# The opening's modulation blocks: all eight summed on VectorE instead of five, in a four-stage fp32 kernel

### What does this kernel compute?

```python
cond = jax.nn.silu(c)                       # (1, 1024)
mod = cond @ ada_w[l] + ada_b[l]            # ada_w[l]: 1024 x 3072
shift, scale, gate = jnp.split(mod, 3, axis=-1)
h = x * (1.0 + scale[:, None, :]) + shift[:, None, :]
proj = h @ w_in                             # then split into u, v, z_a, x_b, z_b
```

### Which lines change?

All eight blocks are formed by VectorE's sum; the one-column matmuls on `ada_first` are gone. VectorE no longer adds its two accumulators: TensorE adds them in PSUM, with four column sums of ones in place of two. The constant products become 18 before the columns of block 0 (begun as soon as `cols` has landed) and 8 behind them. Columns of block k+1 are always taken in the middle of block k's values. VectorE's order is now: sum of block 0, low parts of block 0, sum of block 1, and then as before. Two waits of the loads (blocks 6 and 7 of `ada_first` lie where blocks 0 and 1 or `ada_raw` are) go by `open_acc` instead of `first_full`.

```diff
--- before.py
+++ after.py
@@ -73,8 +73,6 @@
 NMAT = _m
 
 
-DIRECT = (0, 1, 2)
-SUMMED = tuple(k for k in range(8) if k not in DIRECT)
 FIRST = 3
 GROUPS = ((0,), (1,), (2, 3, 4, 5), (6, 7, 8, 9), (10, 11))
 GROUP_OF = {u: g for g, units in enumerate(GROUPS) for u in units}
@@ -950,7 +948,7 @@
             def open_ada(k):
 
                 if k >= DC - 2:
-                    sp.wait_ge(first_full, k - (DC - 2) + 1)
+                    sp.wait_ge(open_acc, k - (DC - 2) + 1)
                 src = adat[0:2 * SEC, :, P * k:P * k + P].rearrange("i p d -> p i d")
                 sp.dma_start(ada_first[k][:].rearrange("p e i d -> p (e i) d"), src).then_inc(ada_first_landed[k], 16)
 
@@ -1010,7 +1008,7 @@
                     if q >= 2 * SEC + 2:
                         sp.wait_ge(ada_done, pieces_summed(q - 1))
                     elif q == 2 * SEC:
-                        sp.wait_ge(open_acc, len(SUMMED))
+                        sp.wait_ge(open_acc, DC)
                     units, i = piece_at[q]
                     w = len(units)
                     n = P // w
@@ -1073,18 +1071,13 @@
             def open_columns(k):
 
                 bk = 7 - k % 2
-                if k in DIRECT:
-                    pe.wait_ge(ada_first_landed[k], 16)
-                    for e in range(2):
-                        for i in range(SEC):
-                            ins = pe.matmul(bank[:, bk, e:e + 1], ada_first[k][:, e, i, :], cond[:, i:i + 1],
-                                            start=i == 0, stop=i == SEC - 1, skip_group_check=True)
-                else:
-                    pe.wait_ge(const_in, 16)
-                    pe.wait_ge(open_acc, SUMMED.index(k) + 1)
-                    for e in range(2):
-                        ins = pe.matmul(bank[:, bk, e:e + 1], acc[:, k % 2, P * e:P * e + P], ones[:, 0:1],
-                                        start=True, stop=True)
+                pe.wait_ge(const_in, 16)
+                pe.wait_ge(open_acc, k + 1)
+                for e in range(2):
+                    for i in range(2):
+                        a = 2 * P * i + P * e
+                        ins = pe.matmul(bank[:, bk, e:e + 1], acc[:, k % 2, a:a + P], ones[:, 0:1],
+                                        start=i == 0, stop=i == 1, skip_group_check=True)
                 ins.then_inc(first_full, 1)
 
             def open_values(k):
@@ -1093,7 +1086,7 @@
                 pe.wait_ge(h_lo_done, k + 1)
                 pe.wait_ge(open_lo, 2 * k + 1)
                 for b in range(NB):
-                    if b == 2 and k + 1 in SUMMED:
+                    if b == 2 and k + 1 < DC:
                         open_columns(k + 1)
                     blk = slice(b * P, (b + 1) * P)
                     ins = mm3(bank[:, b, :], h_hi[:, k, blk], h_lo[:, k, blk], w_hi[bf][:, w], w_lo[bf][:, w],
@@ -1117,16 +1110,12 @@
             def opening():
 
                 pe.wait_ge(cols_in, 16)
-                keep_busy(3)
-                pe.wait_ge(cond_done, 1)
+                keep_busy(18)
                 open_columns(0)
-                keep_busy(4)
-                open_columns(1)
+                keep_busy(8)
                 for k in range(DC):
                     open_values(k)
                     open_u(k)
-                    if k + 2 in DIRECT:
-                        open_columns(k + 2)
                     if k == DC - 2:
                         pe.wait_ge(ws_done, 1)
                         pe.matmul(bank[:, 7, :], ones, ws[:].rearrange("p h t -> p (h t)"), start=True,
@@ -2299,7 +2288,7 @@
 
                 even, odd = acc[:, k % 2, 0:2 * P], acc[:, k % 2, 2 * P:4 * P]
                 dve.wait_ge(ada_first_landed[k], 16)
-                if k - 2 in SUMMED:
+                if k >= 2:
                     dve.wait_ge(first_full, k - 1)
                 for i in range(SEC):
                     to = (odd if i % 2 else even).rearrange("p (e d) -> p e d", e=2)
@@ -2308,8 +2297,9 @@
                         ins = dve.tensor_scalar(to, src, c, None, ALU.mult)
                     else:
                         ins = dve.scalar_tensor_tensor(to, src, c, to, ALU.mult, ALU.add)
-                    link(ins, int(i < SEC - 1))
-                dve.tensor_tensor(even, even, odd, ALU.add).then_inc(open_acc, 1)
+                    if i < SEC - 1:
+                        link(ins, 1)
+                ins.then_inc(open_acc, 1)
 
             def open_low(k):
 
@@ -2331,8 +2321,11 @@
                     for e in range(w):
                         for i in range(w):
                             dve.tensor_copy(dst[n * e:n * e + n, :, i], src[n * i:n * i + n, :]).then_inc(cond_spread, 1)
-                for k in range(DC):
-                    if k + 1 in SUMMED:
+                open_piece(0)
+                open_low(0)
+                open_piece(1)
+                for k in range(1, DC):
+                    if k + 1 < DC:
                         open_piece(k + 1)
                     open_low(k)
 
```

### What does the profiler show before the change?

How to read it: one execution, slowest core, us unless ns; L and a number is a source line. 1 busy time by engine, 2 the same in 40 slices (tenths; PEclk the granted TensorE clock), 3 DMA queues, 4 the chain that set the end, 5 groups by cost and what they waited for, 6 DMA issues and landing times.

```text
span 1318.4 us, 17815 instructions
## 1 busy us (share of the span) xinstructions
PE 1296.2 (98%) x6722; PEld 1103.1 (84%) x6722; DVE 942.1 (71%) x1456; ACT 590.4 (45%) x926; POOL 347.6 (26%) x254
## 2 busy tenths in 40 slices
PE   8999999999999999999999999999999999999997
PEld 7788888778897888888888878888888988888887
DVE  3776655886687658888678888777785577776663
ACT  2532322221254347566422586653452477734441
POOL 0000210055620005656434221122115322221122
PEclk9999999999999999999999999999999999999999
DMA  9747666446726720111244211213523111212111
GB/s 290 224 149 210 187 198 200 142 142 194 229 68 175 212 88 25 41 44 58 83 120 149 113 64 65 90 56 111 158 91 119 65 64 64 94 57 74 65 64 64
DMA packets 54724, 155.16 MB, mean 118 GB/s; under 512 B 7152, under 2 KB 30832, under 8 KB 44016
## 3 DMA queue, kind: packets, MB, share of 16 engines
q1 hardware_dynamic: 54640, 154.04, 37.8%
HBM read 151.92 MB, written 2.10 MB: 117 GB/s over the span
## 4 chain that ended last, share of the span: by engine, by line
PE 84%; DVE 8%; issue 4%; ACT 2%; POOL 1%; DMA 1%; SPq 0%; DVEq 0%; POOLq 0%; ACTq 0%
PE bank L1054 23%; PE bank L1056 23%; PE bank L1055 23%; PE bank L1439 2%; PE bank L1424 1%; PE bank L1080 1%; PE bank L1443 1%; PE bank L1312 1%; DVE keep L2609 1%; PE bank L1615 1%; ACT w_hi L1662 1%; PE bank L1640 1%; PE bank L1642 1%; PE bank L1412 1%; PE bank L1411 1%
## 5 line engine op out<-in xcount | busy, mean ns | idle before, releaser
L1054 PE MATMUL bank<-h_lo,w_hi 128*128 128x512 f32 (+1 forms) x1048 | 401.2, 383 | 3.1 <-DVE w_lo L2007 2.3
L1056 PE MATMUL bank<-h_hi,w_hi 128*128 128x512 f32 (+1 forms) x1048 | 396.3, 378 | 0.0
L1055 PE MATMUL bank<-h_hi,w_lo 128*128 128x512 f32 (+1 forms) x1048 | 396.0, 378 | 0.0
L2007 DVE TENSOR_TENSOR w_lo<-w_raw,w_hi 128x2048 fp32r<-128x2048 f32 (+2 forms) x88 | 199.8, 2271 | 75.2 <-ACT w_hi L1662 74.5
L1054 PEld LDWEIGHTS bank<-h_lo,w_hi 128*128 128x128 f32 x1048 | 197.2, 188 | 40.0 <-DVE w_lo L2007 2.5
L1056 PEld LDWEIGHTS bank<-h_hi,w_hi 128*128 128x128 f32 x1048 | 197.1, 188 | 37.2
L1055 PEld LDWEIGHTS bank<-h_hi,w_lo 128*128 128x128 f32 x1048 | 197.3, 188 | 35.9 <-issue 0.5
L1662 ACT ACTIVATE w_hi<-w_raw 128x2048 fp32r<-128x2048 f32 (+2 forms) x87 | 159.1, 1829 | 90.6 <-PE bank L1056 85.1
L2035 DVE SCALAR_TENSOR_TENSOR acc<-ada_raw,cond_four,acc 128x1024 f32<-128x1024 f32 x62 | 88.5, 1428 | 3.3
L1790 ACT ACTIVATE tmp<-bank 128x512 f32<-128x512 f32 x48 | 28.5, 596 | 79.6 <-PE bank L1056 78.4
L2609 DVE TENSOR_TENSOR_SCAN keep<-keep,rmats 128x127 f32<-128x127 f32 (+2 forms) x64 | 57.8, 942 | 1.0
(11 more groups left out here) (369 smaller groups left out, 2680.9 us busy)
## 6 DMA issues: line engine op xcount, KB each, us to landing
w_raw<-wt SPq DMA_DIRECT2D x78, 1024.0 KB, 5.3
ada_raw<-adat SPq DMA_DIRECT2D x256, 128.0 KB, 2.9
ada_first<-adat SPq DMA_DIRECT2D x8, 1024.0 KB, 7.9
ada_raw<-adat SPq DMA_DIRECT2D x32, 256.0 KB, 5.5
w_raw<-wt SPq DMA_DIRECT2D x8, 640.0 KB, 4.0
spare_raw<-wt SPq DMA_DIRECT2D x3, 1024.0 KB, 5.1
x<-xt SPq DMA_DIRECT2D x8, 256.0 KB, 8.0
w_raw<-wt SPq DMA_DIRECT2D x16, 128.0 KB, 4.1
```

The source lines that it names most:

```text
L1054: pe.matmul(dst, ah, bl, start=start, stop=False, skip_group_check=True)
L1055: pe.matmul(dst, al, bh, start=False, stop=False, skip_group_check=True)
L1056: return pe.matmul(dst, ah, bh, start=False, stop=stop, skip_group_check=True)
L2007: dve.tensor_tensor(w_lo[wb[T]][:, 0:n], w_raw[wb[T]][:, 0:n], f(w_hi[wb[T]][:, 0:n]), ALU.subtract).then_inc(w_lo_done, 1)
```

### How fast was the old version?

| | |
|---|---|
| runs, us | 1317.13, 1322.27, 7397.71 (median 1322.27) |
| profiled execution, us | 1320.33 |
| its span, us | 1318.4 |
| busy in the span | PE 98%, PEld 84%, DVE 71%, ACT 45%, POOL 26% |
| chain that ended last | PE 84%, DVE 8%, issue 4%, ACT 2% |
| DMA, first two of 40 slices of 33 us | 290 and 224 GB/s |
| mean granted TensorE clock | 0.997 |

### What was predicted before the run?

TensorE was taken to bound the kernel, busy 98% of the span. First product near 14.5 us, plus 43 us of blocks, 1.1 and 2 us, ends the opening at 60.6, 8 us earlier: 1320 less 8 is 1312 us, range 1304 to 1319.

### Faster or slower?

Change in run time: -0.5%.

The changed kernel takes 1314.05 us (median of 10 runs, 1312.18 to 1315.78), the kernel before 1319.92 us (10 runs, the one of 7397.71 among them): 5.9 us or 0.5% less, ratio 0.995 with a 95% interval of 0.9935 to 0.9964.

The account below looks back on a forecast made before the run.

Parts of the forecast that it names:

- The first product 9.3 us earlier, at about 14.5 us: Start of the opening: column sums stand at 11.7 us instead of 14.4, then 2.8 us to the first real product.
- VectorE's eight steps: Block 0's modulation sum on VectorE: first loads there at 7.41 us, then about 3.3 us for the steps.
- 5.4 us a block, 1.0 us of it column sums: All eight blocks on TensorE: 18 matmuls of about 0.245 us plus about 1.0 us column sums each, 43 us.
- the product of ones: TensorE in the opening: 1.1 us added to the 43 us of the eight blocks.
- 2 us for waits at blocks 1 and 2: Opening: VectorE keeps up at some 4.6 us a block, but blocks 1 and 2 come late behind sums and loads.
- loads allow it: End of the opening: DMA share falls to 0.46 at 50 to 55 us; last block's data stand by about 52.5 us.
- The end of the opening 8 us earlier: First product behind the opening: at 60.6 us instead of 68.6.
- All of it carried to the end: Behind the opening: any lead or lag of TensorE's queue lasts to the end, so 1320 less 8 is 1312 us.
- The low clock as the way to lose: Opening: waits for VectorE's sums keep TensorE at low clock, 8 to 9 us a block, near 1340 us; over 2% slower: 0.02.

### Why was the prediction right?

**The main cause.** The forecast was 1312 us, with a range of 1304 to 1319, from an opening (the first 70 us) that would end 8 us earlier. The kernel took 1314.05 us instead of 1319.92, 5.9 us less, and in the traces its opening ends 6.8 us earlier. The cause is that the one-column matmuls that formed the modulation of blocks 0, 1 and 2 left TensorE's queue: 6.96, 6.83 and 3.63 us of them, 17.4 us in all, the first two ahead of the first real product. With those sums moved to VectorE, but its accumulators added and the constant products counted as before, the kernel took 1314.42 us against 1320.37, the same gain as with the whole change. This is the step the prediction built on, and it held. Only 6.8 of the 17.4 us show, because TensorE waits for the new chain in their place: the first product came 8.3 us earlier, and from there to the end of the opening it took 46.3 us instead of 44.8, though the third group had stood in the 44.8.

**The first product 9.3 us earlier, at about 14.5 us.** It came at 15.35 us, 8.3 earlier. VectorE's eight steps were done at 10.38 us, a little ahead of the 10.7 that was reckoned, but the column sums stood at 12.5 and not at 11.7. In this kernel they queued behind the 18 constant products, whose last weight load ended at 11.4. With 3 constant products in their place they began at 10.61 but took 1.84 us instead of 0.95 and stood at 12.45: the 0.8 us was due either way, as queue or as low clock, and the sum had a term for neither. From the column sums to the product it took 2.9 us, as the 2.8 taken from the trace of before.

**5.4 us a block, 1.0 us of it column sums.** Measured: 5.3 us a steady block and 0.95 us of column sums, 0.8 from their start to that of the next product. But the sum took eight groups of them behind the first product where there are seven: those of block 0 stand ahead of it and were in the 14.5 already, so the last block took 4.5 us. Without their waits the blocks came to 41.6 us instead of 43; the product of ones to 0.9 us, not the 1.1 that was put on rows which do not show it. The four column sums in place of two are a loss, not a gain. Made alone in the kernel before, this part slowed it by 0.24% (interval 0.07 to 0.42%) and ended the opening 1.5 us later. In the changed kernel it hides mostly behind the loads: with the add put back on VectorE the opening ended only 0.85 us earlier, and with half of the modulation load left out the same edit moved it by 1.25 us (59.39 to 58.14).

**2 us for waits at blocks 1 and 2, and "loads allow it".** This was the weak step. The loads were only asked when the last block would stand, not when each one would. Block 0 took 7.34 us, 2.0 more than the steady 5.3, for VectorE's sum of block 1 came after the low parts of block 0; block 2 took 6.90 us, 1.6 more, for the data of block 3 had not landed. With 0.1 at block 1 that is 3.7 us, not 2. With half of the modulation load left out, block 2 took 5.3 us and the opening ended at 59.4 instead of 61.7 us (0.6 of this lay ahead of the first product), while block 0 still took 7.34: so the wait at block 2 is the loads', that at block 0 VectorE's. When TensorE's work shrank, the loads became the next limit. Before, ScalarE waited once for a block's weights after the first 10 us, 2.5 us; after the change six times, 18.6 us in all, and the blocks' weights came 5.6 us apart where TensorE needs 5.3. Where the wait falls varies: in the execution with fewer constant products block 2 took 5.29 us, and later blocks 0.1 to 0.4 us more.

**The end of the opening 8 us earlier.** From the first product to the end 46.1 us were reckoned and 46.3 measured. That is luck: 1.7 us too little for waits stood against 1.6 too much for column sums and the product of ones. So the end came 6.8 us earlier (68.44 to 61.65), 1.2 short of the 8: 0.85 us by the first product, 0.2 by this remainder, and 0.2 because 68.6 was taken for the end before.

**All of it carried to the end.** Right in kind: the 6.8 us stood unchanged for 290 us. In the profiled execution a stretch of 3.4 us at the lower clock at 356 us, in work both kernels do alike and which the kernel before did at the high clock, took 1.5 us of the lead, and 0.7 came back later, 0.5 of it in a shorter wait for VectorE at 411 us. The two kernels whose traces have no such stretch, the one with the moved sums alone and the one with the add put back on VectorE, kept their leads of 7.3 and 7.6 us up to 410 us and had 7.9 and 8.7 at the last matmul. But the profile sees one execution of each kernel, so how much of the 0.9 us between 6.8 and the measured 5.9 is due to such stretches is not settled.

**The low clock as the way to lose.** It did not come about. Even with 3 and 4 constant products in place of 18 and 8 the kernel took 1314.27 us. Six products of block 0 ran at the low clock there, and the column sums of block 1 still began at 18.30 us against 18.34, since VectorE's sum of block 1 was not ready sooner. The Trainium skill, "TensorE: Matmul & The Clock Gate", Part 1, gives 426.7 ns from start to start of a 512-column matmul at 1.2 GHz and 215.7 ns at 2.4 GHz; this case's traces agree on the first (0.42 to 0.43 us) and show 0.23 us for the second, with a weight load for each matmul. The same part says that the moment at which the clock first rises varies from run to run of the same kernel. No kernel here was traced twice; in different kernels' traces the stretches at half clock lie at 19, 34, 353, 356, 410, 411 and 421 us.

### What carries over to other kernels?

Work of one column is dear on the engine that bounds the kernel: it pays a whole weight load per column (6.90 us of weight loads beside 6.96 us of one-column matmuls for one block), and moving it to an engine with room won its queue time, up to the next limit. Before summing such a gain to the end, lay the arrival of each block's data beside the new, faster pace, not only the last one's. And test the parts of a change one by one: here one of three gave the gain, one gave nothing, and one (four column sums for two, to spare an engine that was busy 4.97 of 5 us but not in charge) cost a little. Count each piece of work once, too: here the columns of block 0 were counted twice, and only a wait that was put too small made up for it.

### What did the runs show of the hardware?

- TensorE's record is full in the kernel before from 10 to 25 us (5.00 of 5 us busy in each window), mostly with one-column fp32 matmuls (16 for each block), and yet the clock was not high behind them: the real products ran at 0.63 us from 23.7 to 27 us. In the same kernel with the accumulators added in PSUM they did so from 23.7 to 29 us.
- In the kernel before the granted clock fell to 0.50 in this window, 0.8 us after the one-column matmuls of block 2 had ended (columns: busy PE, PEld, DVE, ACT, POOL, granted clock, DMA share, GB/s):

```profile
33.90:37.20 3.30, 3.30 (x9) 2.56 (x8) 2.04 (x6) 1.99 (x4) 0.00 (x0) 0.50 1.15 300
```

- With the accumulators added in PSUM the same group stands at 30.4 to 34.1 us, and no such fall follows. So the group does not always bring one.
- In the first 27 us of the trace of the kernel before the granted clock reads 1.00 while matmuls take 0.63 us. The durations are to be believed there; the records of the clock begin at 27 us.
- With 18 constant products of 196 columns, issued without pause from 2.84 us, the clock was up early: its records in that trace begin at 8.2 us, at 1.00, and the real products of block 0 take 0.50 us and then 0.39. With 3 of them the records begin at 18.5 us, and six products of block 0 take 0.63 us.
- Five of the seven other traces have one stretch at half clock between 353 and 421 us, of 3.4 us; the kernel before has none there in its profiled execution. Where nothing else differs around it (at 356 us in the changed kernel, at 353 with half of the load and the add on VectorE) it costs 1.5 us of the lead. At 410, 411 and 421 us it stands next to a wait for VectorE that differs too (3.2, 1.8 and 3.3 us, against 2.3 before), and the lead falls by 2.5, 1.1 and 3.0 us.
